# Order of the expert weights' loads: by use from pair 8 on instead of from pair 12 on

## The chip, the cores and the metric

The kernel runs on one core of a Trainium2 chip. The metric is the device time of one execution in microseconds, lower is better; the median of several executions counts.

## The reference, cut to what matters

One decoder layer over 256 tokens of width 1024, all in f32: attention (a banded half and a block half), an output projection, then a mixture of experts, then a gated per-layer embedding. The change touches the loading of the experts' weights:

```python
# N_GROUPS 4, EXPERTS_PER_GROUP 8, 32 experts, top 1 group, top 2 experts in it
def run_block(args):
    xb, e = args
    return (jax.nn.silu(xb @ w_g[e]) * (xb @ w_u[e])) @ w_d[e]
...
x = x + hier_moe(...)
gate = sigmoid(rms_norm(x, ple_norm) @ w_ple_gate)
x = x + gate * rms_norm(p @ w_ple_proj, ple_out_norm)
```

`w_g` and `w_u` are 1024x512 for each expert, `w_d` is 512x1024: 6 MB an expert, 192 MB for all 32.

## The kernel before

Every expert is run, two at a time: 16 pairs, each expert of a pair with up to 64 token slots. TensorE holds one expert in the upper and one in the lower half of its columns. A pair needs 12 slots of weights of 1 MB each: slots 0 to 3 are gate weights (half 0 of both experts, then half 1), 4 to 7 up weights, 8 to 11 down weights.

**Places.** `ring` in SBUF has 12 places of 1 MB. Slots 0 to 3 have only these: slot s of pair i goes where slot s of pair i - 1 was. Slots 4 to 11 (`TWICE`) have a second place each for the odd pairs, in spaces that attention has left (`xo_space`, `wo_space`, `qh_space`, `qn_space`, and `pg_space` for 8 to 11), so that slot s of pair i goes where pair i - 2 was.

**PE in a pair** (`pair_step`, products recorded under L765 for gate and up, L779 for down). The order is gate half 0, gate half 1, up half 0, up half 1, transposes of the activation, down half 0, down half 1. Between them stand the products that mix the pair before into the output (L806) and the transposes of the next pair's token rows (L748). Ahead of each half PE waits for the two slots that it reads. The last product of each slot counts up `slots_read`. Pair 0 stands by itself, pairs 1 to 14 in loops of two, pair 15 at the end.

**After pair 8** (`PLE_TURN` = 4) PE does the projection of p (L700, 16 matmuls) and waits for ScalarE, which empties it (L1096, L1098).

**SP's loads.** One engine, SP, issues all weights, one 1 MB transfer a slot, in the order of its program; a load that has to wait for its place holds up all behind it. All go to the same queue, and the transfers land in the order of their issue. `pair_loads` takes the order of the slots as an argument. There are three:

- `TWICE_FIRST`: 4 to 11, then 0 to 3
- `BETWEEN`: 4 to 7, 0 to 3, 8 to 11
- `BY_USE`: 0 to 11, the order in which PE reads them

Pairs 0 and 1 are loaded by hand during attention. Then come `LEAD_TURNS` = 4 turns of two pairs by `TWICE_FIRST` (pairs 2 to 9), pairs 10 and 11 by `BETWEEN`, and the rest, 12 to 15, by `BY_USE`. After the last pair SP loads `w_ple_gate` into places 8 to 11 of `ring` (L357), which GpSimd scales row block by row block (L478) and PE multiplies at the end (L884).

Of the kernel before, what the change touches and what calls it, by code (L numbers as in the profile page):

```python
# [54 lines left out]
def build_program(nc, t, out):  # L55
# [13 lines left out]
    PAIRS = E // 2  # L69
    RING = 12  # L70
    TWICE = range(4, RING)
    LEAD_TURNS = 4
    PLE_TURN = 4
    BY_USE = range(RING)
    TWICE_FIRST = (*TWICE, *range(TWICE[0]))
# [8 lines left out]
    with ctx:  # L84
# [147 lines left out]
        def expert_slot(pair, s):  # L232


            part, half, e = s // 4, (s % 4) // 2, s % 2
            w = (w_g, w_u, w_d)[part]
            v = w.rearrange("(i two) (s p k) n -> i two s p (k n)", two=2, s=2, p=P)
            return v[bass.ds(pair, 1), e, half].rearrange("i p c -> p (i c)")
# [5 lines left out]
        def place(s, odd):  # L244
            if s not in TWICE or not odd:
                return ring[:, s, :]
            if s < 8:
                return (xo_place, w_out_place, qh_place, ht_place)[s - TWICE[0]]
            return pg_space[:, (s - 8) * SLOT:(s - 7) * SLOT]
# [5 lines left out]
        def landed(s, odd):  # L255
            return odd_slot_in[s] if odd and s in TWICE else slot_in[s]
# [30 lines left out]
        def _(sp):  # L287
# [41 lines left out]
            def pair_loads(i, pair, odd, slots=TWICE_FIRST):  # L329
                for s in slots:  # L330
                    sp.wait_ge(slots_read, RING * (i - (2 if s in TWICE else 1)) + (s + 1))
                    if s == 8:
                        sp.sem_inc(pair_asked, 1)
                    sp.dma_start(place(s, odd), expert_slot(pair, s)).then_inc(landed(s, odd), 16)

            for s in range(TWICE[0]):
                sp.wait_ge(slots_read, s + 1)
                sp.dma_start(place(s, True), expert_slot(1, s)).then_inc(landed(s, True), 16)
            with sp.Fori(0, LEAD_TURNS) as turn:
                pair_loads(turn * 2 + 2, turn * 2 + 2, False)  # L340
                pair_loads(turn * 2 + 3, turn * 2 + 3, True)
            pair_loads(2 * LEAD_TURNS + 2, 2 * LEAD_TURNS + 2, False, BETWEEN)
            pair_loads(2 * LEAD_TURNS + 3, 2 * LEAD_TURNS + 3, True, BETWEEN)
            with sp.Fori(LEAD_TURNS + 1, PAIRS // 2 - 1) as turn:
                pair_loads(turn * 2 + 2, turn * 2 + 2, False, BY_USE)
# [1227 lines left out]
```

## Time and profile before

| | |
|---|---|
| median of 3 runs | 616.78 us (616.75 to 619.54) |
| time of the profiled execution | 614.52 us |
| its span, first to last instruction | 612.6 us |
| PE busy | 583.7 us, 95% |
| expert weights | 192 transfers of 1 MB |
| granted clock of TensorE | 1.00 |

The span is what the profile's rows are measured in; the 1.9 us more of its own time lie around it. Busy times of PE are modelled ends of pipelined matmuls. The pairs run from about 122 us to 575 us; attention stands before, the gated embedding behind.

### The profile page before, as it was taken

What the parts mean: (1) busy time and instruction counts of PE and PEld (TensorE: products, weight loads), DVE (VectorE), ACT (ScalarE), POOL (GpSimd) and SP (SyncE); (2) the same over time, 40 slices, a digit from 0 to 9 for tenths busy, and PEclk for the clock granted to TensorE, in tenths of its full rate; (3) what the DMA queues carried; (4) which work ended last, traced back from release to release, by engine and by line L of the source; (5) the groups of instructions that cost most, each with busy time, mean ns of one, the idle gap of its engine ahead of it and who ended that gap; (6) DMA issues with size and microseconds to landing.
All of it is one profiled execution on the core that took longest, in us unless ns stands there. A gap on an engine that the chain in (4) does not pass through costs nothing.

```text
span 612.6 us, 7320 instructions
## 1 busy us (share of the span) xinstructions
PE 583.7 (95%) x2498; PEld 239.2 (39%) x2498; DVE 149.9 (24%) x349; ACT 132.1 (22%) x353; POOL 86.6 (14%) x79
## 2 busy tenths in 40 slices
PE   6999989999999999997979799899999999999997
PEld 3454455734333333333333333333433333333445
DVE  1054863521121211121202020111121120211242
ACT  2029456412102020202020203120201202020131
POOL 1223331021011010101010101010101101000510
PEclk9999999999999999999999999999999999999999
DMA  8999947799999999999999999999899999999701
GB/s 344 293 233 347 420 167 285 282 354 423 419 421 421 419 423 420 422 420 422 419 423 420 422 420 420 370 423 421 351 381 424 422 419 421 421 422 419 304 17 52
DMA packets 37615, 225.54 MB, mean 368 GB/s; under 512 B 5513, under 2 KB 8145, under 8 KB 13020
## 3 DMA queue, kind: packets, MB, share of 16 engines
q1 hardware_dynamic: 32416, 218.90, 87.9%
q10 hardware_dynamic: 2812, 4.34, 2.5%
q0 software_dynamic: 2368, 2.06, 1.2%
q8 instruction: 10, 0.16, 0.1%
q14 instruction: 9, 0.07, 0.0%
HBM read 229.15 MB, written 2.12 MB: 378 GB/s over the span
## 4 chain that ended last, share of the span: by engine, by line
PE 75%; DMA 18%; DVE 4%; ACT 1%; issue 1%; POOL 0%; SPq 0%; DVEq 0%; ACTq 0%; POOLq 0%
PE bank L765 29%; DMA ring<-in_w_exp_gate 17%; PE bank L779 14%; PE bank L806 8%; PE bank L508 6%; PE bank L884 5%; PE bank L600 3%; PE bank L748 2%; PE bank L700 1%; PE bank L792 1%; PE bank L739 1%; PE bank L578 1%; DMA ring<-in_w_in 1%; PE bank L567 1%; PE bank L553 1%
## 5 line engine op out<-in xcount | busy, mean ns | idle before, releaser
L765 PE MATMUL bank<-ring,wo_space 128*64 128x512 f32 x768 | 172.9, 596 | 12.7 <-DMA ring<-in_w_exp_gate 9.9
L765 PEld LDWEIGHTS bank<-ring,wo_space 128*64 128x64 f32 x768 | 53.5, 137 | 126.0 <-issue 125.3
L806 PE MATMUL bank<-wo_space 128*128 128x512 f32 x128 | 66.9, 627 | 0.0
L1461 DVE TENSOR_TENSOR xs<-xs,bank 128x512 f32<-128x512 f32 x64 | 43.9, 687 | 80.2 <-PE bank L806 80.2
L779 PE MATMUL bank<-pg_space,wo_space 128*64 128x512 f32 x256 | 56.7, 595 | 0.1
L459 POOL TENSOR_TENSOR wo_space<-zero 128x1024 f32<-128x1024 f32 x15 | 28.2, 1883 | 201.7 <-PE bank L748 194.1
L779 PE MATMUL bank<-ring,wo_space 128*64 128x512 f32 x256 | 56.7, 595 | 0.0
L1079 ACT ACTIVATE wo_space<-bank 128x512 f32<-128x512 f32 x16 | 9.6, 597 | 174.0 <-PE bank L765 174.0
L508 PE MATMUL bank<-ring,xo_space 128*128 128x512 f32 x96 | 45.4, 624 | 0.7 <-DMA ring<-in_w_in 0.7
L1465 DVE COPY wo_space<-bank 128x512 f32<-128x512 f32 x16 | 11.1, 691 | 129.2 <-PE bank L779 129.2
L1081 ACT COPY wo_space<-bank 128x512 f32<-128x512 f32 x16 | 9.4, 586 | 143.8 <-PE bank L792 143.8
L463 POOL DMA_INDIRECT wo_space<-h_rows,token_row x15 | 15.7, 1044 | 166.9 <-DVE token_row L1472 166.9
L1071 ACT ACTIVATE wo_space<-bank,g_ffn 128x128 f32<-128x128 f32 x128 | 37.2, 398 | 2.3 <-PE bank L708 2.3
L1493 DVE TENSOR_TENSOR wo_space<-wo_space,bank 128x512 f32<-128x512 f32 x16 | 11.0, 688 | 106.0 <-PE bank L765 106.0
L806 PEld LDWEIGHTS bank<-wo_space 128*128 128x128 f32 x128 | 20.6, 189 | 34.6 <-issue 34.6
L779 PEld LDWEIGHTS bank<-pg_space,wo_space 128*64 128x64 f32 x256 | 18.0, 137 | 33.1 <-issue 33.1
L779 PEld LDWEIGHTS bank<-ring,wo_space 128*64 128x64 f32 x256 | 17.6, 137 | 33.4 <-issue 33.4
L600 PE MATMUL bank<-wo_space,xo_space 128*128 128x512 f32 x64 | 29.2, 598 | 0.3 <-ACT xo_space L983 0.3
L765 PE MATMUL bank<-wo_space 128*64 128x512 f32 x64 | 29.2, 598 | 0.0
L765 PE MATMUL bank<-xo_space,wo_space 128*64 128x512 f32 x64 | 29.2, 598 | 0.0
L765 PE MATMUL bank<-qh_space,wo_space 128*64 128x512 f32 x64 | 28.8, 592 | 0.0
L765 PE MATMUL bank<-qn_space,wo_space 128*64 128x512 f32 x64 | 28.8, 592 | 0.0
(188 smaller groups left out, 498.9 us busy)
## 6 DMA issues: line engine op xcount, KB each, us to landing
ring<-in_w_exp_gate SPq DMA_DIRECT2D x64, 1024.0 KB, 15.9
ring<-in_w_exp_up SPq DMA_DIRECT2D x32, 1024.0 KB, 18.6
ring<-in_w_exp_down SPq DMA_DIRECT2D x32, 1024.0 KB, 18.6
pg_space<-in_w_exp_down SPq DMA_DIRECT2D x32, 1024.0 KB, 21.2
qn_space<-in_w_exp_up SPq DMA_DIRECT2D x8, 1024.0 KB, 20.9
wo_space<-in_w_exp_up SPq DMA_DIRECT2D x8, 1024.0 KB, 19.0
qh_space<-in_w_exp_up SPq DMA_DIRECT2D x8, 1024.0 KB, 18.6
xo_space<-in_w_exp_up SPq DMA_DIRECT2D x8, 1024.0 KB, 17.0
```

The source lines that it names most:

```text
L459: pool.tensor_tensor(x_slots, zeros, zeros, ALU.mult).then_inc(rows_clear, 1)
L463: pool.indirect_dma_start(x_slots, None, h_rows, bass.IndirectOffsetOnAxis(ap=token_row[:, 0:1], axis=0), bounds_check=T - 1, oob_is_err=F ...
L508: mm = pe.matmul(bank[:, 3 * j + n, :], xT[j][:, k, :], w_in_sb[:, k, n * 512:(n + 1) * 512], start=(k == 0), stop=(k == KD - 1))
L600: mm = pe.matmul(bank[:, PJ_BANKS[j][g][n], :], oT[j][:, g, i, :], w_out_sb[:, 4 * g + i, n * 512:(n + 1) * 512], start=(i == 0), stop=(i ...
L748: mm = pe.transpose(bank[:, b, k * P:(k + 1) * P], x_slots[:, (4 * b + k) * P:(4 * b + k + 1) * P], ident[:, :])
L765: mm = pe.matmul(bank[e * SLOTS:(e + 1) * SLOTS, 2 + part, :], xTe[:, 4 * half + k, e * SLOTS:(e + 1) * SLOTS], w[e][:, k, :], start=(half ...
L779: mm = pe.matmul(bank[e * SLOTS:(e + 1) * SLOTS, 6 + n, :], actT[:, m, e * SLOTS:(e + 1) * SLOTS], w[e][:, m % 2, n * 512:(n + 1) * 512], ...
L806: pe.matmul(bank[:, 4 * j + n, :], swT[:, j * P:(j + 1) * P], y_sb[:, n * 512:(n + 1) * 512], start=True, stop=True).then_inc(mix_mm, 1)
L884: mm = pe.matmul(bank[:, b, 0:width], xfT[:, j, k, :], w_pg[:, k, c0:c0 + width], start=(k == 0), stop=(k == KD - 1))
L1071: actv.mul(xTe[:, 4 * b + k, :], bank[:, b, k * P:(k + 1) * P], g_ffn[:, 4 * b + k:4 * b + k + 1]).then_inc(xte_ready, 1)
L1461: V.tensor_tensor(xn, xn, bank[:, 4 * j + n, :], ALU.add).then_inc(mix_added, 1)
L1465: V.tensor_copy(y_sb[:, 512:1024], bank[:, 7, :]).then_inc(y1_ready, 1)
```

## The change

`LEAD_TURNS` goes from 4 to 2.

```diff
     RING = 12
     TWICE = range(4, RING)
-    LEAD_TURNS = 4
+    LEAD_TURNS = 2
     PLE_TURN = 4
     BY_USE = range(RING)
     TWICE_FIRST = (*TWICE, *range(TWICE[0]))
```

The loads of the pairs are then issued in these orders:

| pairs | before | after |
|---|---|---|
| 2 to 5 | `TWICE_FIRST` | `TWICE_FIRST` |
| 6, 7 | `TWICE_FIRST` | `BETWEEN` |
| 8, 9 | `TWICE_FIRST` | `BY_USE` |
| 10, 11 | `BETWEEN` | `BY_USE` |
| 12 to 15 | `BY_USE` | `BY_USE` |

Places, semaphores, counts waited for, and all that the other engines do are the same.

## Rows read from the trace of the kernel before

**Rows 1.** The page: busy time of PE, and the chain that ended last.

```profile
PE 583.7 (95%) x2498; PEld 239.2 (39%) x2498; DVE 149.9 (24%) x349; ACT 132.1 (22%) x353; POOL 86.6 (14%) x79
...
PE 75%; DMA 18%; DVE 4%; ACT 1%; issue 1%; POOL 0%; SPq 0%; DVEq 0%; ACTq 0%; POOLq 0%
PE bank L765 29%; DMA ring<-in_w_exp_gate 17%; PE bank L779 14%; PE bank L806 8%; PE bank L508 6%; PE bank L884 5%; PE bank L600 3%; PE bank L748 2%; PE bank L700 1%; PE bank L792 1%; PE bank L739 1%; PE bank L578 1%; DMA ring<-in_w_in 1%; PE bank L567 1%; PE bank L553 1%
```

**Rows 2.** PE's waits, 120 to 570 us: total, times, longest.

```profile
PE bank L765 <- DMA ring<-in_w_exp_gate: 9.9, 4, 3.1
PE bank L765 <- ACT wo_space L1098: 2.8, 1, 2.8
PE bank L792 <- DVE wo_space L1493: 0.9, 1, 0.9
```

**Rows 3.** Chain of waits, 228 to 352 us: start, length, what.

```profile
232.53 23.66 DMA ring<-in_w_exp_gate
...
260.61 26.09 DMA ring<-in_w_exp_gate
...
290.99 26.20 DMA ring<-in_w_exp_gate
...
321.61 26.11 DMA ring<-in_w_exp_gate
347.71 0.14 issue
347.85 3.65 PE bank L765 x16
```

**Rows 4.** Table of stretches (last columns: granted clock, DMA share, GB/s).

```profile
256.19:347.71 91.52, 82.22 (x366) 30.12 (x366) 16.21 (x30) 12.34 (x36) 8.74 (x6) 1.00 1.01 421
347.71:477.10 129.39, 126.44 (x546) 46.48 (x546) 21.71 (x39) 21.53 (x61) 12.69 (x9) 1.00 0.98 402
477.10:568.70 91.60, 91.21 (x407) 32.99 (x408) 16.93 (x30) 13.30 (x38) 6.55 (x5) 1.00 1.01 421
```

**Rows 5.** Chain of waits, whole span: down products of pairs 10 and 14.

```profile
432.71 7.02 PE bank L779 x32
...
541.45 7.02 PE bank L779 x32
```

**Rows 6.** Loads of L334 issued from 540.7 to 541.5 us.

```profile
L334 SPq DMA_DIRECT2D pg_space<-in_w_exp_down x1: 2012/2012/2012, 540.8 to 540.8; - x1
...
DMA to landing us min/median/max: 28.0/28.0/28.0
```

**Rows 7.** Timeline of PE: start, length, work [idle before], last down products.

```profile
567.86 7.09 PE L779 MATMUL bank<-pg_space,wo_space 128*64 128x512 f32 x32
```

**Rows 8.** Timeline of PE, gates of pairs 5 and 6.

```profile
256.33 3.65 PE L765 MATMUL bank<-ring,wo_space 128*64 128x512 f32 x16 [0.58 <-DMA ring<-in_w_exp_gate]
...
286.83 3.65 PE L765 MATMUL bank<-ring,wo_space 128*64 128x512 f32 x16 [3.10 <-DMA ring<-in_w_exp_gate]
```

**Rows 9.** Timeline of PE, pair 9: both gate halves, down.

```profile
385.13 3.65 PE L765 MATMUL bank<-ring,wo_space 128*64 128x512 f32 x16 [2.81 <-ACT wo_space L1098]
...
391.08 3.65 PE L765 MATMUL bank<-ring,wo_space 128*64 128x512 f32 x16
...
405.45 7.09 PE L779 MATMUL bank<-pg_space,wo_space 128*64 128x512 f32 x32
```

**Rows 10.** Timeline of SP's issues: start, length, work.

```profile
362.11 6.18 SPq L334 DMA_DIRECT2D ring<-in_w_exp_up  x4
388.78 6.78 SPq L334 DMA_DIRECT2D ring<-in_w_exp_gate  x4
...
422.86 1.77 SPq L334 DMA_DIRECT2D pg_space<-in_w_exp_down  x4
443.33 6.84 SPq L334 DMA_DIRECT2D ring<-in_w_exp_gate  x4
```

**Rows 11.** Loads of L334 issued from 443.2 to 443.6 us.

```profile
DMA to landing us min/median/max: 4.8/4.8/4.8
```

**Rows 12.** Timeline of POOL, scaling of the last chunk.

```profile
579.09 2.21 POOL L478 TENSOR_SCALAR ring<-ring,gT 128x1024 f32<-128x1024 f32 x2 [0.34 <-DMA ring<-in_w_ple_gate]
```

**Rows 13.** Timeline of PE, products with `w_ple_gate`.

```profile
579.69 3.70 PE L884 MATMUL bank<-ring 128*128 128x512 f32 x8 [0.24 <-ACT ring L1121]
...
584.50 24.34 PE L884 MATMUL bank<-ring 128*128 128x512 f32 x72 [0.24 <-ACT ring L1121]
```

**Rows 14.** SP's own waits over the whole span: total, times, longest.

```profile
SPq L334 <- PE bank L765: 236.8, 52, 20.5
```

## The prediction

> **What bounds the kernel now.** I read the page first. PE is busy for 95% of the span and the chain that ended last is 75% PE, but 17% of it is one kind of transfer, the gate weights into `ring` [rows 1]: two bounds lie close together. The view of PE's waits between 120 and 570 us, the stretch of the 16 pairs, says what the second one costs now: 9.9 us in four waits for `ring<-in_w_exp_gate`, the longest 3.1. The 2.8 us on L1098 belong to the projection of p after pair 8, and nothing else passes 1 us [rows 2]. The chain of waits in order of time places the four: each link runs from the issue of slot 1 of a pair to its landing, some 24 to 26 us later, and PE starts the gate 0.14 us behind it. The last lands at 347.71 (321.61 + 26.11) [rows 3]. These are the gates of pairs 5, 6, 7 and 8. From there on PE never waits for weights.
>
> The table of stretches tells why. Between 256 and 348 us the DMA engines are full at 421 GB/s [rows 4]. From the landing of slot 1 of pair 5 (232.53 + 23.66 = 256.19) to that of pair 8 (347.72) 36 slots of 1 MB land in 91.53 us [rows 3], which is 2.542 us a slot and 30.5 us a pair. PE alone needs less: the down products start at 432.71 and, four pairs later, at 541.45, so 27.19 us a pair [rows 5]. So the transfers lose 3.3 us on PE in each pair, and what decides is how far ahead they are and whether they ever stop. They do stop a little: from 348 to 477 us the rate is 402 GB/s, from 477 to 569 it is 421 again [rows 4].
>
> **The end of the stream.** The last weights, slot 11 of pair 15, are issued at 540.8 and take 28.0 us: landed at 568.8 [rows 6]. PE reads them in the second half of the last down products, which starts at 567.86 and takes 7.1 us [rows 7], so at about 571.35. Slack of the last transfer: 2.6 us. That is the number on which the change turns: the four waits cannot all be won, because a PE that comes 9.9 us earlier would reach this slot before it has landed.
>
> **The change part by part.** No transfer, product or wait is added; SP issues the same 168 loads of pairs 2 to 15. What changes is their order in pairs 6 to 15. Cost of the instructions: nothing on either side.
>
> *Removed: the waits at the gates.* Loads by `TWICE_FIRST` bring slots 0 to 3 of a pair last, so its gate needs 12 of 12 slots of the pair. Loads by use need 2. I number the slots after the landing at 256.19 and let each take 2.542 us. New order: 1 and 2 are slots 2 and 3 of pair 5; then pair 6 with slots 4 to 7 (3 to 6), 0 to 3 (7 to 10), 8 to 11 (11 to 14); pair 7 the same way (15 to 26); pair 8 by use is 27 to 38, and so on to pair 15, 111 to 122. PE without the wait begins gate 6 at 286.83 - 3.10 = 283.73 [rows 8]; then 310.9, 338.1, and, with pair 8 and the projection behind it (347.85 to 385.13 now, 37.3 us [rows 3, 9]), gate 9 at 375.4 and gate 10 at 402.6.
> Slot 1 of pair 6 is number 8 and lands at 276.5, 7.2 us early. Of pair 7 it is number 20: 307.0, 3.9 early. Of pair 8, number 28: 327.4, 10.7 early. Of pair 9, number 40: 357.9, 17.5 early. The waits at gates 6, 7 and 8 go; that at gate 5 (0.58 us, ahead of the change's first load [rows 8]) stays. So 9.3 us come free.
> The up and down slots now land later against their use, and that is what hides the reordering: slots 8 and 9 of pair 6 are numbers 11 and 12, landed by 286.7, and its down products start 20.3 us after its gate (385.13 to 405.45 in pair 9 [rows 9]), at 304.0. 17 us of cover.
>
> *Where the 9.3 us go.* The lead then falls by 3.3 us a pair, from 14.2 at gate 10 (slot number 52 at 388.4). Number 110, slot 11 of pair 14, lands at 535.8, and PE wants it 9.3 us before its present time, at about 535.6 (541.45 + 3.5 - 9.3): the first new wait. Number 122, the last slot, lands at 256.19 + 122 x 2.542 = 566.3, where PE would want it at 562.0. So some 4.4 us of waiting come back, in the last two pairs, in pieces of 0.5 to 2 us. The sum: PE starts its last half at 566.3 + 0.14 = 566.4 instead of 571.35, **4.9 us earlier**. The same from the other side: slack now 2.6, and 2.5 us by which the stream is shorter because it never stops (568.8 - 566.3), less 0.14.
>
> *The price of the stop in the present run*, bounded from both sides. By the landing of slots it is those 2.5 us. Below: nothing regained, gain 2.5. Above: the byte rates, 129.4 us x (421 - 402)/421 = 5.8 us [rows 4], gain 8.3. I take 2.5, since a slot has landed when its slowest engine is done, and the spacing measures just that; the byte rate counts the idle time of the faster ones too. One stop is plain: SP issues slot 0 of pair 12 at 443.33, 18.7 us after its last load (422.86 + 1.77) [rows 10], into an empty queue, and it lands 4.8 us later [rows 11].
>
> *What is queued behind the new wait.* By use, slots 0 to 3 stand at the head of a pair, are single buffers, and wait for the gate products of the pair before, 3.65 us after these start (385.13 to 388.78 [rows 9, 10]); slots 4 to 11 stand behind them on SP though their places are free. The queue must not run dry meanwhile. One load into an empty queue takes 4.8 us, of which 2.5 are its turn, so it has to be issued 2.3 us before the landing of the one ahead. The tight place is the first pair after the projection: gate 9 at 375.4 releases slot 0 of pair 10 at 379.1, and the slot ahead, number 50, lands at 383.3: 1.9 us to spare. Its slot 2 is released 5.95 us later (385.13 to 391.08 [rows 9]), number 52 lands at 388.4: 1.1 us to spare. In pairs 7, 8, 9 and 11 the same sum leaves 4 us and more.
> In the Trainium skill, the page "DMA: Bandwidth & Descriptors", section "Anatomy of one DMA — SWDGE (gpsimd) path", puts a fixed cost of about 2.0 us and bytes/436e9 on a transfer. As an estimate by that page one such load into an empty queue would take 4.4 us and the tight place would have 0.3 us more to spare. The row here has 4.8 us; that path is not the one of these loads.
>
> *The tail.* The four loads of `w_ple_gate` stand behind slot 11 of pair 15. GpSimd starts scaling the last chunk at 579.09 and needs 2.2 us, so it ends at 581.3. PE takes that chunk's second row block at the last quarter of the half block that begins at 584.50 (one takes 3.70), at about 587.2 [rows 12, 13]: 5.9 us spare. The stream ends 2.5 us earlier and PE 4.9, so 3.5 us stay. Nothing is lost here.
>
> **Sum against its own time.** Span 612.6 - 4.9 = 607.7 us. The profiled execution took 614.52 in all; the three timed ones have a median of 616.78, 2.3 above it. I apply the same difference: 616.8 - 4.9 = **611.9 us**, 0.8% faster.
>
> **The rivals.**
> A. Forecast: the stream never stops, and becomes the bound again in pairs 14 and 15. 611.9.
> B. The stream stops after the projection. For it: the margin there is 1.1 us, and slots 0 to 3 block eight free places. Against it: at its present stop the kernel loses only 2.5 us in all, with the lead much larger. Each microsecond of stop costs one of the end. A stop as long as the present one leaves 2.5 us: 614.3. **To be slower than before** it must exceed 4.9 us; at 8.5 us it costs 3.6: 620.4. That would need gate 9 to release its slots 9.6 us later than worked out. SP does wait 20.5 us for the gate of pair 9 already now, with more loads in flight ahead of it [rows 14].
> C. The lead is spent differently: all waits are won. It needs 122 slots in 305 us, 2.50 us each, or a stream that has stopped much longer than the spacing shows; for it speaks only the byte rate [rows 4]. 616.8 - 9.3 = 607.5.
> D. The change does nothing to the end: the stream is the bound throughout, the four waits only move to pairs 14 and 15, and neither stop nor slack is there to be won. 616.8. For it: in the first waits PE is 0.14 us behind a landing [rows 3]. Against it: from 348 us on PE shows no wait for weights [rows 2], so it has slack there.
> The Trainium skill, "HBM Reference", section "Specifications (TRN2)", gives a core about 358 GB/s when both of a pair stream and about 425 alone. As an estimate, at 358 a slot would take 2.93 us, 35 us a pair against PE's 27, and D would hold. The trace does not agree with the lower figure: it moves 421 [rows 4].
>
> **How the numbers follow.** Chances: A 0.66, B with a gain of 1 to 3.5 us 0.15, B slower 0.04, C with anything over 7 us 0.06, D 0.09. The likeliest time is 611.9. A's own range is 610.0 (4.4 us of stop regained, a little over half way from 2.5 to the byte rates' 5.8) to 613.3 (a stop of 1.4 us at the tight place). The range goes on to 614.8, past B's 614.3, and leaves out C, D and B slower, 0.19 together. A change under 0.5%, 3.1 us, can't be told from none here. Faster than 613.7: all of A and C and 0.06 of B, 0.78. Within 0.5%: the other 0.09 of B and 0.08 of D, 0.17. Slower: 0.04, and 0.01 of D for the spread of the timed runs, 0.05.
>
> **What would show it.** In the profile after: a wait of 0.6 us at gate 5 as now, and no wait of PE for `ring` between 280 and 350 us; gates 9 and 10 at about 375.4 and 402.6; a granted clock of 1.00 as now [rows 4]; 421 GB/s without a dip from 390 to 569; the last slot landed near 566.3; new waits of PE for weights, 4 to 5 us together, from about 525 us on, at `pg_space`, `ring` and the odd places. A dip in the rate near 385 us shows B. No waits at all in the last two pairs show C. I am wrong if the last slot lands after 568, or well before 566.

## The result, and the profile after

| | before | after |
|---|---|---|
| median of 6 runs | 616.95 us (615.66 to 619.54) | 609.35 us (608.84 to 611.18) |
| profiled execution | 614.52 us | 608.86 us |
| its span | 612.6 us | 606.9 us |

The ratio is 0.9878, 95% interval 0.9854 to 0.9901: 7.6 us faster by the medians. The forecast was 4.9 us faster, 611.9, with a range from 610.0: the sign and the way were right, the size was not. Between the two profiles lie 5.7 us; the other 1.9 are not in them.

The page of the changed kernel, busy time and chain that ended last (against [rows 1]):

```profile
PE 584.0 (96%) x2498; PEld 239.3 (39%) x2498; DVE 150.0 (25%) x349; ACT 132.1 (22%) x353; POOL 86.6 (14%) x79
...
PE 79%; DMA 14%; DVE 4%; ACT 1%; issue 1%; POOL 0%; SPq 0%; DVEq 0%; ACTq 0%; POOLq 0%
PE bank L765 30%; PE bank L779 15%; PE bank L806 8%; PE bank L508 6%; DMA ring<-in_w_exp_up 5%; PE bank L884 5%; DMA pg_space<-in_w_exp_down 5%; DMA ring<-in_w_exp_gate 4%; PE bank L600 3%; PE bank L748 2%; PE bank L792 1%; PE bank L700 1%; PE bank L739 1%; PE bank L578 1%; DMA ring<-in_w_in 1%; PE bank L567 1%
```

PE's busy time is the same; the links of the chain through transfers are other ones. PE's waits from 120 to 570 us say which (against [rows 2]):

```profile
PE bank L765 <- ACT wo_space L1098: 2.8, 1, 2.8
PE bank L765 <- DMA ring<-in_w_exp_gate: 1.7, 2, 1.3
PE bank L765 <- DMA qn_space<-in_w_exp_up: 1.1, 1, 1.1
...
PE bank L765 <- DMA ring<-in_w_exp_up: 0.8, 1, 0.8
...
PE bank L779 <- DMA pg_space<-in_w_exp_down: 0.3, 1, 0.3
```

9.9 us of waits for gate weights have become 3.9 us for weights of all kinds. The timeline of PE places them (start, length, work, idle before it and what ended it). Gates 6, 7 and 8 start without a wait, gate 9 behind the projection as before (against [rows 8, 9]), and the new waits are all in pairs 14 and 15:

```profile
283.18 3.60 PE L765 MATMUL bank<-ring,wo_space 128*64 128x512 f32 x16
...
310.36 3.60 PE L765 MATMUL bank<-ring,wo_space 128*64 128x512 f32 x16
...
337.54 3.60 PE L765 MATMUL bank<-ring,wo_space 128*64 128x512 f32 x16
...
374.78 3.65 PE L765 MATMUL bank<-ring,wo_space 128*64 128x512 f32 x16 [2.81 <-ACT wo_space L1098]
...
402.01 3.60 PE L765 MATMUL bank<-ring,wo_space 128*64 128x512 f32 x16
...
525.76 3.65 PE L765 MATMUL bank<-ring,wo_space 128*64 128x512 f32 x16 [0.83 <-DMA ring<-in_w_exp_up]
...
540.68 3.65 PE L765 MATMUL bank<-ring,wo_space 128*64 128x512 f32 x16 [1.32 <-DMA ring<-in_w_exp_gate]
...
565.53 3.65 PE L779 MATMUL bank<-pg_space,wo_space 128*64 128x512 f32 x16 [0.27 <-DMA pg_space<-in_w_exp_down]
```

The end of the chain of waits shows the same edge: start, length, what. The last weights are issued at 537.89, land at 565.40, and PE starts its last half 0.14 us behind them, where before it had 2.6 us to spare ([rows 6, 7]).

```profile
537.89 27.51 DMA pg_space<-in_w_exp_down
565.40 0.14 issue
565.53 3.65 PE bank L779 x16
```

The table of stretches (last columns: granted clock, DMA share, GB/s), cut at the same places of the stream as [rows 4]:

```profile
255.80:347.30 91.50, 91.36 (x407) 33.49 (x408) 17.95 (x33) 12.48 (x37) 9.78 (x7) 1.00 1.01 421
347.30:477.10 129.80, 126.98 (x556) 47.07 (x557) 22.25 (x39) 22.83 (x66) 11.95 (x9) 1.00 1.00 415
477.10:565.40 88.30, 84.50 (x370) 30.02 (x366) 14.89 (x27) 11.86 (x34) 6.26 (x5) 1.00 1.01 420
```

In the first stretch PE is now busy for all of it (82.2 us before), in the last it has gaps; the middle one has moved from 402 to 415 GB/s. SP's timeline shows why the stream no longer stops: the release of pair 10's first slot comes at 378.59, about as worked out (379.1), while pair 9's last load (issued at 354.69) lands at 382.1; before, SP issued into an empty queue at 443.33 ([rows 10]). It is a near thing: only two transfers are in flight when it issues, and the stream moves 397 GB/s from 360 to 380 us and 405 from 380 to 400 instead of 421, which is a small part of the dip that the prediction named as the sign of rival B.

```profile
350.46 6.24 SPq L334 DMA_DIRECT2D pg_space<-in_w_exp_down  x4
378.59 6.86 SPq L334 DMA_DIRECT2D ring<-in_w_exp_gate  x4
385.63 2.06 SPq L334 DMA_DIRECT2D ring<-in_w_exp_up  x4
```

### The profile page after: what moved, and what is told of

It is laid out like the page before. It is cut to its first block, busy times and chain, and to the rows that moved or that the text cites. A ratio compares the mean times of both kernels' runs of the same rounds, so it can differ in the third digit from the quotient of the medians.

```text
span 606.9 us, 7320 instructions
## 1 busy us (share of the span) xinstructions
PE 584.0 (96%) x2498; PEld 239.3 (39%) x2498; DVE 150.0 (25%) x349; ACT 132.1 (22%) x353; POOL 86.6 (14%) x79
## 4 chain that ended last, share of the span: by engine, by line
PE 79%; DMA 14%; DVE 4%; ACT 1%; issue 1%; POOL 0%; SPq 0%; DVEq 0%; ACTq 0%; POOLq 0%
PE bank L765 30%; PE bank L779 15%; PE bank L806 8%; PE bank L508 6%; DMA ring<-in_w_exp_up 5%; PE bank L884 5%; DMA pg_space<-in_w_exp_down 5%; DMA ring<-in_w_exp_gate 4%; PE bank L600 3%; PE bank L748 2%; PE bank L792 1%; PE bank L700 1%; PE bank L739 1%; PE bank L578 1%; DMA ring<-in_w_in 1%; PE bank L567 1%
```

## The experiments

Two questions: does the stream of weights set the end of the changed kernel, as forecast (theory S in the expectations), and where are the 1.9 us that the two profiles don't show?

| kernel | median, us | its kernel before | ratio, 95% interval |
|---|---|---|---|
| changed kernel, again | 609.62 | 616.56 | 0.9894 (0.9866 to 0.9921) |
| kernel before, again | 617.04 | 616.56 | 1.0005 (0.9983 to 1.0028) |
| `LEAD_TURNS` = 1 | 610.92 | 616.56 | 0.9914 (0.9887 to 0.9940) |
| `LEAD_TURNS` = 3 | 615.77 | 616.56 | 1.0001 (0.9979 to 1.0023) |
| slower PE, before | 618.47 | 616.33 | 1.0040 (1.0018 to 1.0061) |
| slower PE, after | 609.28 | 616.33 | 0.9884 (0.9857 to 0.9911) |
| less to load, before | 616.96 | 616.33 | 1.0016 (0.9991 to 1.0041) |
| less to load, after | 604.95 | 616.33 | 0.9813 (0.9779 to 0.9847) |
| filler of 24 at the gates, before | 616.15 | 616.52 | 0.9996 (0.9978 to 1.0013) |
| filler of 20 at the gates, before | 616.12 | 617.21 | 0.9979 (0.9955 to 1.0003) |
| down halves split, after | 610.03 | 616.52 | 0.9893 (0.9866 to 0.9920) |
| up and down halves split, after | 610.19 | 617.21 | 0.9896 (0.9861 to 0.9931) |

**Less to load.** Of the down slots of pairs 12 to 15 only one half is loaded; the other half of these weights is left out (edit condensed).

```diff
-def pair_loads(i, pair, odd, slots=TWICE_FIRST):
+def pair_loads(i, pair, odd, slots=TWICE_FIRST, down=SLOT):
...
-        sp.dma_start(place(s, odd), expert_slot(pair, s))...
+        c = slice(0, down if s >= 8 else SLOT)
+        sp.dma_start(place(s, odd)[:, c], expert_slot(pair, s)[:, c])...
...
+# pairs 12 to 15: down=SLOT // 2
```

> The kernel before with the down slots of pairs 12 to 15 loaded by half only (16 transfers of 0.5 MB instead of 1 MB; the other half of these weights is left as it was, so the result is another). The stream is 20 us shorter. Theory S: PE bounds this stretch, so the time stays: ratio 0.998 to 1.001. Rival (the stream is the bound): up to 5 us faster.

> The changed kernel with the same 16 half transfers in pairs 12 to 15 (half of these down weights is not loaded). Theory S: the new waits of the last two pairs vanish and PE is the bound to the end: 4 us faster than the changed kernel, last down half at about 561.5, ratio to before near 0.981. Rival (PE is the bound already): no change from the changed kernel.

Both as theory S has it. 20 us of transfers less are worth nothing to the kernel before (1.0016) and 4.4 to 4.7 us to the changed one (604.95 us against its 609.35 and 609.62). The chain of waits of the latter has no transfer at the end, and its last down products start at 558.62 in one piece, the second half at about 562.1:

```profile
549.21 7.02 PE bank L768 x32
556.23 1.07 PE bank L809 x2
...
558.62 7.09 PE bank L782 x32
565.70 3.63 PE bank L809 x8
```

**A slower PE.** The transposes of the activation are done twice in pairs 9 to 15 (edit condensed).

```diff
-    for m in range(MF):
+    for m in (*range(MF), *range(MF)) if again else range(MF):
         mm = pe.transpose(bank[:, 4, m * P:(m + 1) * P], ...)
```

> The kernel before, with the four transposes of the activation done twice in pairs 9 to 15: about 0.43 us more of PE in each, 3.0 us in all, no transfer changed. Theory S: PE is the bound there, so all of it shows: +3.0 us on before, ratio 1.005. Rival (the stream is the bound of both): 0.

> The same 3.0 us more of PE in pairs 9 to 15 of the changed kernel. Theory S: it has 4 us of waits for weights in the last two pairs, which swallow it: within 0.5 us of the changed kernel, ratio to before 0.988 to 0.989, last landing near 565.4 still. Rival (PE is the bound of both): +3.0 us, ratio 0.993. This is also the test of theory K: what a slightly slower PE costs each kernel.

PE's period rises from 27.19 to 27.66 us, which two rows of the chain of waits show (down products of pairs 10 and 11, kernel before with the edit), 3.3 us in seven pairs:

```profile
436.00 7.02 PE bank L779 x32
...
463.66 7.02 PE bank L779 x32
```

The kernel before pays it (1.0040, some 2 us), the changed one does not (0.9884, no slower than the changed kernel by itself). So it is shown that before PE and after the stream has the last word, and that the waits of pairs 14 and 15 are a cushion for a PE that falls behind a little in each of the last pairs.

They are no cushion for whatever delays PE. The profile of the changed kernel with the slower PE is its slowest execution, 611.50 us against a median of 609.28, and has a fall of the granted clock (0.83 from 370 to 390 us) at gate 9, where no transpose has been doubled yet. The gate takes 6.66 us instead of 3.65, so SP gets the first place for pair 10 only at 382.49, 0.5 us before the transfer ahead of it lands:

```profile
375.66 6.66 PE L765 MATMUL bank<-ring,wo_space 128*64 128x512 f32 x16 [2.82 <-ACT wo_space L1098]
```

```profile
382.49 6.84 SPq L334 DMA_DIRECT2D ring<-in_w_exp_gate  x4
```

The queue runs short (334 GB/s from 380 to 400 us) and the stream, from the first pair's start to its last landing, takes 446.0 us instead of 444. All of these 2 us are lost here: the slots behind pair 10's gates come at the usual pace. So a late gate 9 lengthens the stream itself.

**Where to switch.** The switch one turn earlier (`LEAD_TURNS` = 1) and one later (3).

```diff
-    LEAD_TURNS = 2
+    LEAD_TURNS = 1      # and, in the other kernel, 3
```

> Switch two pairs earlier (pairs 4 and 5 between, by use from 6 on). Theory S: the waits at gates 5 to 8 are all gone, but it ends with the stream, so nothing is won over the changed kernel. SP is released later relative to the stream while the lead is small: the recurrence of the prediction (landing one slot every 2.49 us plus 0.66 a pair, an issue at least 4.8 us ahead) has a stop of about 2 us near 270 us and the last landing 2.1 us later than in the changed kernel: 2 us slower than it, ratio to before near 0.991 to 0.992. Rival (the waits at the gates are what counts): 0.6 us faster than the changed kernel, ratio 0.987 or less.

> Switch one turn earlier than before instead of two (pairs 8 and 9 between, by use from 10 on). Theory S: the wait at gate 8 goes, but gate 9 comes only 3 us earlier than before while slots 0 to 3 of pair 10 wait for it: the queue runs dry after the projection. The recurrence gives a stop of 5.4 us and a last landing at 572, later than before: no gain at all, ratio 0.998 to 1.003, though PE's waits at the gates drop from 9.9 to 6.9 us. Rival (gain in proportion to the waits removed): a third of the change's gain, ratio 0.996.

With 3 the last weights land at 572.12, as the recurrence gives; with 1 the stream is 1.4 us longer than in the changed kernel, of 2.1 expected. With 3, PE's waits for gates fall (from 9.9 to 6.8 us, the last of which is at gate 15), and nothing is gained. The table of stretches and SP's timeline show the price: from 380 to 391 us the stream moves 145 GB/s, since SP waits from 357.7 to 386.11 for gate 9 with too little ahead of it.

```profile
380.00:391.00 11.00, 8.69 (x38) 3.42 (x40) 1.53 (x3) 1.77 (x6) 1.03 (x1) 1.00 0.39 145
```

```profile
355.58 2.12 SPq L334 DMA_DIRECT2D pg_space<-in_w_exp_down  x4
386.11 6.87 SPq L334 DMA_DIRECT2D ring<-in_w_exp_gate  x4
```

Measured from the first pair's start to the landing of the last weights, the stream takes 443.9 to 444.1 us in three profiles of the changed kernel, 445.4 with 1, and 450.3 with 3. The rival that counts waits removed is refuted: 1 removes one more wait than the change and is 1.3 us slower, 3 removes one and is not faster. Rival B of the prediction, a stop after the projection, is real; it strikes with the switch one turn later than the change.

**More profiles of both kernels.** Theory C in what follows: the waits of 3 us at the gates are what lets the granted clock fall in ordinary executions, and the kernel before pays for such a fall behind gate 8.

> The changed kernel once more. Theory S (the stream of weights sets the end of the changed kernel, PE sets that of the one before): the ratio repeats at 0.988 and the last weights land within 1 us of 565.4. Theory K (on top of S: ordinary executions run at a granted clock a little under 1.00, this costs the kernel before its full amount since PE is its bound from 350 us on, and costs the changed one next to nothing since it waits for weights at the end anyway): the timed gain stays near 7.5 us, above the 5.7 between the two profiles, and over executions the time of the kernel before rises as its clock falls more steeply than that of the changed one. Rival R (plain spread): the gain comes back to 5 to 6 us.

> The kernel before as its own rival, for the spread and for a second profile. Theory K: its profile shows an execution of 614 to 617 us, and where it is above 614.5 the excess lies in PE's own pace after 350 us (a period over 27.2 us a pair, a clock under 1.00), with the last weights landing near 568.8 and more slack there. Rival (the transfers differ from run to run): PE's period is 27.19 us and the excess is in the waits for gate weights at pairs 5 to 8. Ratio 1.000 within 0.2%.

> One more profile of the kernel before. Theory C: one or two falls of the granted clock right behind a gate wait of 3 us (about 288, 318 or 349 us), and a span of 614 to 616 us when one lies behind the gate of pair 8, 612.6 to 613.5 when not.

> Profile for the count: theory C wants a fall of the clock, if any between 250 and 360 us, to lie right behind a gate wait of 3 us, and 1.6 us more from gate 8 to gate 9 if it is behind gate 8.

> The same once more, for the count: with a fall behind gate 8 a span of 614 to 616 us, without it 612 to 613.5 us.

> One more profile of the changed kernel. Theory C: no fall of the clock between 250 and 360 us; at most one behind the 2.8 us wait for the projection at about 374 us, and that one costs nothing at the end, since the waits of the last two pairs take it in. Last weights landed within 1 us of 565.4, measured from the first pair's start at 121.5.

The profiled executions took 614.52, 617.77, 614.01, 613.83 and 619.79 us before, and 608.86, 609.57 and 609.73 after. What sets the long ones apart is the granted clock. The timeline of PE, gate 8 and gate 9, of the kernel before in three of them (gate 8 of the first, whose gate 9 is in [rows 9]; then both in the second and in the fifth):

```profile
347.85 3.65 PE L765 MATMUL bank<-ring,wo_space 128*64 128x512 f32 x16 [3.12 <-DMA ring<-in_w_exp_gate]
```

```profile
349.49 5.14 PE L765 MATMUL bank<-ring,wo_space 128*64 128x512 f32 x16 [3.13 <-DMA ring<-in_w_exp_gate]
...
388.35 3.65 PE L765 MATMUL bank<-ring,wo_space 128*64 128x512 f32 x16 [2.91 <-ACT wo_space L1098]
```

```profile
348.72 6.60 PE L765 MATMUL bank<-ring,wo_space 128*64 128x512 f32 x16 [3.08 <-DMA ring<-in_w_exp_gate]
...
388.95 5.27 PE L765 MATMUL bank<-ring,wo_space 128*64 128x512 f32 x16 [2.81 <-ACT wo_space L1098]
```

The same 16 matmuls take 3.65, 5.14 or 6.60 us behind the same wait. The table of stretches of the fifth profile gives the granted clock, 0.83 and 0.91 over the 20 us around the two gates, so part of each stretch at 1.2 GHz instead of 2.4 (1.00 from 280 to 300 us):

```profile
280.00:300.00 20.00, 16.89 (x72) 5.67 (x70) 3.67 (x7) 1.18 (x2) 1.03 (x1) 1.00 1.01 420
340.00:360.00 20.00, 16.91 (x64) 5.57 (x62) 2.98 (x6) 1.08 (x3) 1.63 (x2) 0.83 1.02 423
380.00:400.00 20.00, 17.19 (x55) 6.21 (x53) 2.13 (x5) 4.48 (x12) 1.03 (x1) 0.91 0.75 304
```

Over all 18 profiles of this study, between 125 and 570 us, the clock fell only behind PE's waits of 2.8 to 3.1 us: behind gate 6 in 5 of the 8 profiles that have that wait, behind gate 7 in none of 3 (a fall behind gate 6 shortens that wait to 1.4 us or nothing), behind gate 8 in 3 of 7, behind the projection in 5 of 18. At gates 6 to 8 it never fell in the ten profiles without waits of 3 us there, and it never fell behind the waits of 2.2 us and less at the other gates. A fall behind gate 6 costs nothing at the end, since gate 7 then waits less (the fourth profile has one and is the fastest). Behind gate 8 or the projection PE is the bound of the kernel before, and pays: from gate 8 to gate 9 take 38.9 and 40.2 us in the two profiles instead of 37.3.
The Trainium skill, "TensorE: Matmul & The Clock Gate", section "Part 1: The HAM clock gate", has the clock follow how busy PE has been, with these two levels. The trace agrees: each of these falls stands beside a wait of PE.

One more fall has nothing to do with the change. In attention, at 80 to 83 us, the clock falls in 13 of the 18 profiles (0.89 from 75 to 90 us), beside a wait of PE of only 1.9 us. The two profiles that the result compares are among the five that lack it. The first pair starts at 121.0 to 121.9 us in those five and at 121.7 to 123.1 in the others, 0.7 us later in the mean, in either kernel. That is about the 0.5 us by which the changed kernel's timed runs lie above its profile.

The timed runs bear this out for the kernel before. Of 93 executions with their mean granted clock on record, 37 have 0.994 or more, with a median of 614.75 us; 56 have 0.992 or less, with a median of 617.19. The changed kernel has 0.996 or more in 12 of 13, and 0.993 in one, which took 611.18 us.

**Filler in the place of the waits.** Kernel before, spare transposes ahead of the gates of pairs 5 to 8, loads unchanged.

```diff
+    for n in range(filler):      # 24, and 20 in the second kernel; pairs 5 to 8
+        pe.transpose(bank[:, 2, n % 4 * P:(n % 4 + 1) * P], ident[:, :], ident[:, :])
     gate_or_up(odd, turn, i, 0, 0)
```

> The kernel before with 24 spare 128x128 transposes of the identity ahead of each gate of pairs 5 to 8, about 2.6 us of PE work in the place of its waits of 3.1 us; loads and their order are as before. Theory C (the waits of 3 us at the gates of pairs 6, 7 and 8 are what lets the granted clock fall to 0.5 for a few us in ordinary executions, at about 288 and 349 us; the fall behind gate 8 is paid in full, 1.6 us, since PE is the bound from there on; the profiled execution of before happened to have none): no fall of the clock at 288 or 349 us, a period of 27.2 us from pair 8 on with gate 9 some 37.3 us after gate 8, and a median 1.5 to 2 us below before, ratio 0.997. Rival (the falls have nothing to do with the waits): the same falls, ratio 1.000 to 1.001.

> As warm_before, but 20 spare transposes instead of 24, since 24 took 2.9 us each time and left gate 8 1.2 us late. By the profile of warm_before 20 take 2.4 us: gate 5 is 1.9 us late, gate 6 1.0, gate 7 0.1, gate 8 waits 0.8 us for its weights and starts with them as in the kernel before. Theory C (the clock falls behind the waits of 3 us, and that is the part of the gain which was missed): no fall of the clock between 250 and 360 us, all executions near the low cluster of before, median 614.3 to 615.2, range under 2 us. Rival: the clock falls all the same, or the median stays at 616 to 617 and the range at 5 us.

No fall of the clock at gates 6 or 8 in either profile, and in the 24 executions of the two kernels the mean granted clock is 0.992 or less only once, against 56 of 93 without filler. With 24, the filler is longer than meant (2.9 us) and makes gate 8 1.2 us late by itself; its twelve executions lie within 1.5 us of each other (615.47 to 616.94), the 17 of the kernel before beside it within 5.5. With 20, gate 8 starts with its weights, as in the kernel before. The median is 616.12 against 617.21, and the interval (0.9955 to 1.0003) just takes in no change; 614.3 to 615.2 had been expected. Its profile shows a fall that the filler does not touch, behind the projection:

```profile
348.21 3.65 PE L765 MATMUL bank<-ring,wo_space 128*64 128x512 f32 x16 [0.73 <-DMA ring<-in_w_exp_gate]
...
385.50 4.98 PE L765 MATMUL bank<-ring,wo_space 128*64 128x512 f32 x16 [2.82 <-ACT wo_space L1102]
```

The five of its twelve executions with a mean clock of 0.997 or more took 614.12 to 615.18 us, as expected; the seven with less took 616.03 to 617.80, and the profile is one of these.

So it is shown that the falls behind the gates go with the waits. What they cost is known less well: the filler of 20 wins 1.1 of the 1.9 us by the medians, with an interval that reaches from none to all. What the filler leaves is at least in part falls behind the projection. Why the changed kernel has these so seldom in its timed runs is not shown; they are not free there, against what was expected, as the profile with the slower PE shows (446.0 us of stream instead of 444).

**Less work behind the last landing.** Changed kernel, slots 10 and 11 of odd pairs in two halves each; then slots 6 and 7 too (edit condensed).

```diff
+    half_slot(pair, 10, 0); half_slot(pair, 11, 0)
+    half_slot(pair, 10, 1); half_slot(pair, 11, 1)
...
-    for n in range(2):
-        for m in range(2 * half, 2 * half + 2):
+    for n, m in [(n, m) for m in (2, 3) for n in range(2)]:   # half 1, odd pairs; waits for the second halves at m = 3
```

> The changed kernel with slots 10 and 11 of the odd pairs loaded as two halves each, first half of both, then second half of both, and the last down half of odd pairs walking its rows first by half, then by columns. If the landing of the last weights sets the end (theory S), PE has only half as much to do behind it: 1.75 us earlier, less a little for the later copy of y, 1.0 to 1.75 us faster than the changed kernel, ratio to before 0.985 to 0.987. If PE's own work sets the end, no change from it, ratio 0.989, or slower by the two extra issues a pair.

> The changed kernel with slots 6, 7, 10 and 11 of the odd pairs in two halves each, and PE waiting for the second halves in the middle of its half. In split only the down half was so divided, and the wait for slot 7 of pair 15 took its place, 0.46 us behind. Theory S: with both divided the next chain runs through slot 5 or slot 1 of pair 15, 1.3 to 1.7 us earlier: 0.8 to 1.5 us faster than the changed kernel, ratio to before 0.986 to 0.988. Rival: 16 more transfers and their issues cost as much as that, ratio 0.989.

Neither is faster than the changed kernel (610.03 and 610.19). The first fails as I had not looked one link further back: in the changed kernel slot 7 of pair 15 is only about 0.4 us behind slot 11 in its effect (PE starts on it at 555.57 and could have started the last half some 9.5 us later, at 565.1 instead of 565.53). The chain of waits of the first split kernel ends in that slot, and its down products run through:

```profile
527.03 29.80 DMA qn_space<-in_w_exp_up
556.83 0.14 issue
...
562.98 7.09 PE bank L800 x32
```

With more transfers the stream is longer: from the first pair's start it takes 445.0 us with 16 more and 447.4 with 32 more, against 444.0. Of the 2.4 us between these two, about 1.2 are there by gate 9, and the rest comes behind a fall of the clock at the projection that this profile also has. So that the second fails on the stream is likely, but not shown by itself. No version tried beats the changed kernel.

## Why the prediction was right or wrong

**The bound and the edge: right.** The last transfer has become the bound; the last half starts 0.14 us behind its landing, 5.8 us earlier than before where 4.9 was worked out. Less to load and a slower PE show both sides of it.

**The waits at the gates: right.** Gates 6, 7 and 8 have none, with slots landed 6.8, 3.5 and 10.1 us ahead (7.2, 3.9 and 10.7 forecast); gates 9 and 10 at 374.8 and 402.0 (375.4 and 402.6).

**The waits that come back: right in kind.** 3.5 us in pairs 14 and 15 (3.9 less 0.4 at gate 5), where 4.4 was forecast.

**The stop regained: too small by 0.5 us.** The last slot landed at 565.40, not 566.3. Of these 0.9 us, 0.4 are the spread between executions: slot 1 of pair 5 landed at 255.80, not 256.19. The 122 slots behind it took 309.6 us, 2.538 each instead of 2.542, where they had taken 312.6 before (568.8 - 256.19). The regained time is 3.0 us, inside the bounds of nothing and 5.8, a little above the 2.5 taken. The queue ran low after the projection but not dry; with the switch one turn later it did.

**Profiled against timed: the step that failed.** "I apply the same difference", 2.3 us, to the changed kernel. Its timed runs lie 0.5 us above its profile, so the step was off by 1.8 us, two thirds of the whole miss of 2.6 (611.9 against 609.35). The 2.3 us were not a constant around the kernel but time inside it: the profile that I read was one of the executions without any fall of the clock. About 0.5 us belong to the fall in attention, which both kernels have; the rest only the kernel before has. Two things should have said so: the median lay 2.3 us above the profile while the lowest of three lay nearly as far above it, and three waits of 3.1 us stood on the path of PE. That falls of the clock make the rest is shown by the timed runs (median 614.75 us at a mean clock of 0.994 and more, 617.19 below), and that those at gates 6 and 8 go with the waits by the profiles and the filler. How the 1.8 us divide between gate 8 and the projection stays open: the filler gives gate 8 some 1.1 us, within a wide interval.

**The rivals.** C, all waits won, did not come: 3.5 us of them are back. D, nothing to be won at the end, did not come either: the last half starts 5.8 us earlier. B is what `LEAD_TURNS` = 3 does, and in small what a fall of the clock at gate 9 does to the changed kernel. The 358 GB/s that the Trainium skill, "HBM Reference", section "Specifications (TRN2)", gives a core when both of a pair stream are not seen in any profile here; a full stretch moves 420 to 421, near the page's figure of about 425 for a core alone.

## What to carry to other kernels

When a wait for loads is removed, count the transfers to the last one and compare with the time at which the consumer would then ask for it: the gain is the slack there plus the stops that the stream loses, not the sum of the waits. A tuned order has an optimum where the queue just does not run dry; one turn either way cost 1.3 and 6 us here. And a profile whose time lies below every timed run has left something out: look in a second profile before adding the difference on both sides.

## What the runs showed of the hardware

- Beside waits of PE of 2.8 to 3.1 us the granted clock fell in some executions and not in others of the same kernel, 13 times at 36 such waits here; 16 gate matmuls then took 5.0 to 6.7 us instead of 3.65. In attention it fell beside a wait of 1.9 us in 13 of 18 profiles.
- In a full queue most loads of 1 MB landed 2.49 us behind the one ahead, and about one in fifteen some 3.1 us behind it, 2.54 in the mean. With 10 or 11 in flight, issuing the next took SP 1.0 us or more, mostly 2.0, in 51 of 65 cases of the two profiles compared; with 9 or fewer it never took 1.0 and mostly 0.33 ([rows 6] has a long one).
- Dividing 1 MB loads into halves made the stream 1.0 us longer for 16 transfers more (one profile).
